# S5 input products on 32 rows of the array each, into four banks, and the S5 output sums in a bank of the second chunk set

## The diff under test

The four input products of a part stand on 32 rows of the array each, with weights and data on the same 32 partitions, and each writes to a bank of its own, banks 4 to 7; before, two stood on 64 rows each at a time and wrote halves of banks 4 and 5. ScalarE evicts the four banks with one instruction in place of two. As the input products now use bank 6, the output sums of tiles 0 to 2 move to bank 2, which is one of chunk set 1; those of tile 3 stay in bank 6. The first product of a tile's output sums comes one unit or more later (after steps 24, 43, 61 and 78 in place of 22, 39, 58 and 76). It waits until the chunk before has been drained from set 1, and the next chunk in set 1 waits until VectorE has evicted the output sums (`s_y`). The input products of tile 0 move from the end of the first gate round into the second (after its units 1 and 3).

```diff
-    PS = [ctx.enter_context(nc.psum_tensor(f"ps{i}", [P, 512], F32)) for i in range(8)]
+    PS = [ctx.enter_context(nc.psum_tensor(f"ps{i}", [P, 512], F32)) for i in range(4)]
+    ps_rest = ctx.enter_context(nc.psum_tensor("ps_rest", [P, 4, 512], F32))
+    PS += [ps_rest[:, i] for i in range(4)]
+    S5_IN = ps_rest[:, :, 0:S]
+    def s5_out(t):
+        return (PS[6] if t == S5_TILES - 1 else PS[2])[:, 0:S]
...
-            if u in (36, 38):
-                s5_input(0, u // 38)
         def s5_input(t, part):
             if part == 0:
                 pe.wait_ge(s_in[t % 2], 32 * (t // 2 + 1))
-                pe.wait_ge(sem["g_x_copied"], 1)
+                if t == 0:
+                    pe.wait_ge(sem["g_x_copied"], 1)
+                    pe.wait_ge(sem["hn_var"], 2)
             if t or part:
                 pe.wait_ge(sem["s_bu"], 2 * t + part)
-            for ii in (0, 2, 1, 3):
-                rows = slice(64 * (ii // 2), 64 * (ii // 2) + 64)
-                m = mm(PS[4 + ii // 2][:, (ii % 2) * S:(ii % 2 + 1) * S], span(S5_B[t % 2] + 2 * part, ii * P, P)[rows],
-                       T(40 + t)[rows], start=ii % 2 == 0)
+            for ii in range(4):
+                rows = quad(ii)
+                m = mm(S5_IN[:, ii], span(S5_B[t % 2] + 2 * part, ii * P, P)[rows], T(40 + t)[rows])
             m.then_inc(sem["s_bu_psum"], 1)
         def s5_product(t, part):
             if part == 0:
                 pe.wait_ge(s_c[t % 2], 16 * (t // 2 + 1))
-                if t == 0:
-                    pe.wait_ge(sem["hn_var"], 2)
+                if t < S5_TILES - 1:
+                    pe.wait_ge(drained[1], H_GATE + 4 + (S5_SLOT[t][15] + 1) // 10 + 1)
                 else:
-                    pe.wait_ge(sem["s_y"], t)
+                    pe.wait_ge(sem["s_bu"], 2 * S5_TILES)
...
-                m = mm(PS[6][own:own + 2 * S5_CH, 0:S], ...
+                m = mm(s5_out(t)[own:own + 2 * S5_CH], ...
...
         def s5_steps(g):
+            if g in (1, 3):
+                s5_input(0, g // 3)
             for t in range(S5_TILES):
                 slot = S5_SLOT[t]
-                if g == slot[12] + 2:
+                if g == slot[15] + 1:
                     s5_product(t, 0)
...
+                for t in range(S5_TILES - 1):
+                    if 40 * (i - 1) + 10 * n <= S5_SLOT[t][15] + 1 < 40 * (i - 1) + 10 * n + UA:
+                        pe.wait_ge(sem["s_y"], t + 1)
                 token_chunk(R, 10 * n + UA, H + n, 1, hid_hi[:, 0], hid_lo[:, 0], UB, between=steps)
...
-            for b in range(2):
-                m = copy(BU[part][:, 2 * b:2 * b + 2], halves(PS[4 + b][:]))
-            m.then_inc(sem["s_bu"], 1)
+            copy(BU[part], S5_IN).then_inc(sem["s_bu"], 1)
...
-            stt(T(40 + t), T(40 + t), vec("s5_d_2", t), PS[6][:, 0:S], ALU.mult, ALU.add).then_inc(sem["s_y"], 1)
+            stt(T(40 + t), T(40 + t), vec("s5_d_2", t), s5_out(t), ALU.mult, ALU.add).then_inc(sem["s_y"], 1)
```

More of the change, by code:

```diff
@@ L1211, in s5_product @@
                 own = 2 * S5_CH * ii
-                m = mm(PS[6][own:own + 2 * S5_CH, 0:S], span(S5_C[t % 2] + 2 * part, ii * P + own, 2 * S5_CH), ROT[part][:, ii],
+                m = mm(s5_out(t)[own:own + 2 * S5_CH], span(S5_C[t % 2] + 2 * part, ii * P + own, 2 * S5_CH), ROT[part][:, ii],
                        start=part == 0, stop=part == 1)
@@ L1872, in gla_steps @@
                 head_squares(0, 44)
-            if u == 39:
-                s5_evict(0, 1)
             if u == 38:
@@ L1886, in s5_evict @@
                     act.wait_ge(sem["s_first"], t)
-            for b in range(2):
-                m = copy(BU[part][:, 2 * b:2 * b + 2], halves(PS[4 + b][:]))
-            m.then_inc(sem["s_bu"], 1)
+            copy(BU[part], S5_IN).then_inc(sem["s_bu"], 1)
         def s5_steps(g):
+            if g in (2, 4):
+                s5_evict(0, g // 4)
             for t in range(1, S5_TILES):
@@ L1920, in _ @@
                     copy(hid_hi[:, 0], T(source, FT)).then_inc(sem["op_hi"], 1)
-                if (i, j) == (0, 37):
-                    s5_evict(0, 0)
                 if j % 10 == 7:
```

## The program it belongs to

```python
# S5 branch: u is 256 tokens x 32 groups x 16 channels, 64 states per group
bu_re = jnp.einsum('sgc,gpc->sgp', us, bb_re)      # input products
bu_im = jnp.einsum('sgc,gpc->sgp', us, bb_im)
_, _, xr, xi = lax.associative_scan(combine, (ar, ai, bu_re, bu_im), axis=0)
y = (jnp.einsum('sgp,gcp->sgc', xr, c_re) - jnp.einsum('sgp,gcp->sgc', xi, c_im)
     + d_skip * us)                                # output sums
z = jax.nn.gelu(y)
o_d = z * jax.nn.sigmoid(z @ s5_glu_w + s5_glu_b)

branches = (o_a, o_b, o_c, o_d)
merged = [jax.nn.sigmoid(h @ w_gate[i] + b_gate[i]) * (branches[i] @ w_branch[i])
          for i in range(4)]
```

## Baseline

| what | value |
|---|---|
| median of 3 runs | 2586.43 us (2584.71 to 2587.82) |
| span of the profiled execution | 2583.7 us |
| TensorE matmul (PE) busy | 2564.6 us, 99% of the span |
| VectorE (DVE) busy | 2003.3 us, 78% |
| ScalarE (ACT) busy | 1369.5 us, 53% |
| chain that ended last | PE 92%, DVE 4%, ACT 1%, DMA 1% |
| mean granted TensorE clock | 0.999 of full speed |

### Profiler output for the unedited kernel

How to read it: one execution, slowest core, us unless ns; L and a number is a source line. 1 busy time by engine, 2 the same in 40 slices (tenths; PEclk the granted TensorE clock), 3 DMA queues, 4 the chain that set the end, 5 groups by cost and what they waited for, 6 DMA issues and landing times.

```text
span 2583.7 us, 34752 instructions
## 1 busy us (share of the span) xinstructions
PE 2564.6 (99%) x12080; PEld 2129.4 (82%) x12080; DVE 2003.3 (78%) x2580; ACT 1369.5 (53%) x1809; POOL 252.5 (10%) x312
## 2 busy tenths in 40 slices
PE   9999999999999999999999999999999999999998
PEld 8888888888888887888888777888788888888887
DVE  6898788788878889876686888787856666666898
ACT  6545566656665656455556444444644444444444
POOL 0021022223222000080000000000000000000000
PEclk9999999999999999999999999999999999999999
DMA  9667788878787986756555775799566666666785
GB/s 319 227 216 253 228 278 265 282 256 309 255 288 252 318 275 211 265 172 224 174 178 168 254 242 195 247 313 319 175 205 194 192 192 194 193 191 192 259 299 191
DMA packets 278364, 611.08 MB, mean 237 GB/s; under 512 B 19916, under 2 KB 21136, under 8 KB 276336
## 3 DMA queue, kind: packets, MB, share of 16 engines
q1 hardware_dynamic: 273696, 583.53, 69.2%
q0 software_dynamic: 4416, 26.13, 2.8%
q10 hardware_dynamic: 144, 0.01, 0.0%
HBM read 599.08 MB, written 11.29 MB: 236 GB/s over the span
## 4 chain that ended last, share of the span: by engine, by line
PE 92%; DVE 4%; ACT 1%; DMA 1%; issue 1%; SPq 0%; DVEq 0%; ACTq 0%
PE ps L670 92%; DMA w_raw<-in_w_in 1%; DVE w_lo L2111 1%; DVE arena L2106 1%; ACT w_hi L1338 1%; PE ps L807 0%; DVE arena L3104 0%; DMA w_raw<-in_ffn_w_out 0%; PE ps L828 0%; DVE arena L2132 0%; DVE x L2132 0%; ACT arena L1379 0%; PE ps L1254 0%; DVE x L2106 0%; DVE mod_parts L2254 0%
## 5 line engine op out<-in xcount | busy, mean ns | idle before, releaser
L1338 ACT ACTIVATE w_hi<-w_raw 128x1024 fp32r<-128x1024 f32 (+1 forms) x898 | 948.3, 1057 | 1135.5 <-PE ps L670 1037.4
L2111 DVE TENSOR_TENSOR w_lo<-w_raw,w_hi 128x1024 fp32r<-128x1024 f32 x809 | 1001.3, 1240 | 473.0 <-ACT w_hi L1338 468.8
L670 PE MATMUL ps<-w_hi,hop_part 128*128 128x512 f32 x4264 | 1334.2, 391 | 3.2 <-DVE w_lo L2111 2.0
L670 PEld LDWEIGHTS ps<-w_hi,hop_part 128*128 128x128 f32 x4264 | 800.3, 188 | 176.4 <-issue 5.1
L670 PE MATMUL ps<-w_lo,hop_part 128*128 128x512 f32 x2132 | 829.6, 389 | 0.0
L670 PEld LDWEIGHTS ps<-w_lo,hop_part 128*128 128x128 f32 x2132 | 400.3, 188 | 81.5
L670 PE MATMUL ps<-w_hi,hid_hi_part 128*128 128x512 f32 x992 | 387.1, 390 | 0.0
L670 PE MATMUL ps<-w_lo,hid_hi_part 128*128 128x512 f32 x992 | 386.0, 389 | 0.0
L670 PE MATMUL ps<-w_hi,hid_lo_part 128*128 128x512 f32 x992 | 386.0, 389 | 0.0
L2106 DVE SCALAR_TENSOR_TENSOR arena<-arena,cs 128x768 f32<-128x768 f32 x240 | 245.9, 1025 | 0.3
L670 PE MATMUL ps<-hop_part,w_hi 128*128 128x512 f32 (+1 forms) x992 | 236.1, 380 | 2.0 <-ACT w_hi L1338 1.1
(11 more groups left out here) (335 smaller groups left out, 1352.5 us busy)
## 6 DMA issues: line engine op xcount, KB each, us to landing
arena<-in_ada_w SPq DMA_DIRECT2D x256, 384.0 KB, 5.2
w_raw<-in_ffn_w_in SPq DMA_DIRECT2D x176, 512.0 KB, 4.4
w_raw<-in_w_up SPq DMA_DIRECT2D x128, 512.0 KB, 4.3
w_raw<-in_w_down SPq DMA_DIRECT2D x128, 512.0 KB, 4.9
w_raw<-in_w_gate SPq DMA_DIRECT2D x128, 512.0 KB, 4.4
w_raw<-in_ffn_w_out SPq DMA_DIRECT2D x88, 512.0 KB, 4.5
w_raw<-in_w_out SPq DMA_DIRECT2D x64, 512.0 KB, 5.3
w_raw<-in_wide_columns SPq DMA_DIRECT2D x64, 512.0 KB, 4.1
```

The lines of the kernel that those rows point to most:

```text
L670: return nc.tensor.matmul(o, w, r, start=start, stop=stop, skip_group_check=True)
L1338: return nc.scalar.activation(o, i, ACT.Copy, scale=scale)
L2111: V.tensor_tensor(w_lo[:, j % LEAD, :, 0:cols], w_raw[:, j % RAW, :, 0:cols], w_hi[:, j % LEAD, :, 0:cols].bitcast(F32), ALU.subtract).the ...
```

## On the chip

New time over old: 1.0020, so close to no change.

The changed kernel takes 2590.95 us (median of 20 runs, 2589.23 to 2592.8) against 2585.84 us (median of 20 runs, 2584.4 to 2587.82) for the kernel before: a ratio of 1.0020, with a 95% interval of 1.0014 to 1.0026. It is 5.1 us slower.

A forecast was written before the change was run, and what follows sets the result against it. The prediction took TensorE to bound the kernel: 5.9 us lost to waits against 3.9 us gained made 2.0 us on 2586.4, so 2588.4 us, range 2585.5 to 2592.5 us.

The forecast's parts named there:

- this case: Faster side: if the stalls at the branch chunks were absent, about 2582.5 us, still within 0.2%.
- That TensorE's time sets the end: TensorE, busy 99% of the span, shows no wait through the gate rounds; every microsecond added or removed there moves the end.
- The gain: Input products on four row groups overlap like four column groups: eight parts save 0.49 us each, 3.9 us in all.
- The waits: Branch chunks at units 28 and 48 wait for VectorE's evictions of tiles 0 and 1: 4.3 and 1.6 us lost.
- The third eviction: Tile 2's eviction of output sums comes four units ahead of its chunk and costs nothing.
- the fall of the clock: After the 4.3 us idle, about 4 us of matmuls at half speed lose 4 us more: 2592.4 us; slower had 0.20.

The follow-up runs named there:

- a fill of 3.29 us: Changed kernel with 14 identity matmuls run by TensorE before it waits for tile 0's eviction: 2588.8 us, ratio 1.0010 to the kernel before.

## Afterwards

### Why the prediction was right about the waits and short in its sum

The main cause of the 5.1 us is a wait that the move of the output sums brought in. TensorE may not start a branch chunk in the second chunk set until VectorE has evicted the output sums that now stand in one of its banks, and VectorE's eviction was left at a step too late for that: TensorE stood idle for 4.2 us at the first such chunk and 1.5 us at the second. With the eviction put two steps earlier, and nothing else touched, both waits were gone and the kernel took 2582.22 us, against 2586.12 us for the kernel before in the same runs; the change as it was made took 2590.95 us, against 2585.84 us for the kernel before. So 8.7 us came back, and the change became a gain of 0.15% (ratio 0.9985, 0.9976 to 0.9994). The forecast had named this case too: without the waits about 2582.5 us.

Step by step:

- **That TensorE's time sets the end.** Right. The spared matmul time and both waits moved the end by about their own size: with the input products (and their evictions) back on 64 rows the kernel took 2594.51 us, 3.6 us more than the changed kernel, where the traces show eight groups of input products of 0.42 us each, 3.4 us.
- **The gain, forecast as 3.9 us.** Right in kind, a little too large. The forecast took the output products' 0.64 us for eight records (128x32 weights) as what four row groups would need. They needed 0.71 us (32x128 weights), in place of 1.13 us on 64 rows, so each of the eight groups saved 0.42 us, not 0.49 us: 3.4 us in all. The Trainium skill's page "TensorEngine Tiling (Array Packing)", section "Key Properties", says that different tiles can load weights and multiply in parallel; the trace agrees, as two tiles at a time took 1.13 us and four took 0.71 us, though that is not half.
- **The waits, forecast as 4.3 and 1.6 us.** Right. The starts of the two chunks came 4.34 and 1.68 us later than the matmul before them allowed. They could be read before the change, because the eviction's place on VectorE did not change: it hangs on the end of the same unit after which the chunk is due, through ScalarE's copy (1.06 us), VectorE's split (1.23 us), a task (1.22 us) and the eviction (0.48 us). At the second of the three evictions one more unit, 2.7 us, lies in between, which leaves 1.6 us of it. The third eviction, four units ahead of its chunk, caused no wait, as forecast.
The sum by the measured terms: 4.34 + 1.68 + 1.6 - 8 x 0.42 = 4.3 us, and the two restarts add 0.1 us each, as the first matmul of each chunk takes 0.31 to 0.34 us to the next one in place of 0.23: 4.5 us. From the first gate round to the end of the S5 branch's part of the gate stage the lag grew by 4.65 us. The rest of the 5.2 us in the span lies elsewhere: 0.31 us stood there ahead of all that the change moved, and 0.5 us came in the fourth gate round, where ten units took 28.63 us in place of 28.09 us with an idle time of 0.26 us that no engine released (28.09 us again in the kernel with the early eviction); some 0.3 us were won back behind it. What caused these stays open; one profiled execution cannot tell them from the spread of single runs.

The forecast was 2.0 us slower, and it became 5.1 us. Of the 3.1 us between them the clock is 1.6 us, the smaller gain 0.6 us, the restarts 0.2 us and the longer waits 0.1 us. The range (2585.5 to 2592.5 us) held the result because its upper end allowed for the fall of the clock, at more than its price.

### What to carry to other kernels

A wait that is added for a shared bank is priced before it is built: find where the releasing instruction stands on its own engine, follow what that instruction itself waits for, and compare its end with the time at which the waiting engine would arrive. Where the release hangs on the end of the very unit that the waiter has just finished, the chain of engines is a gap on the path, and moving the release earlier can be worth more than the saving that made the bank shared: here 8.7 us against 3.4 us. To the length of a wait on TensorE add what a fall of its clock may cost afterwards: here 1.6 us behind 4.2 us of idle time, and nothing behind 1.5 us.

### What the runs showed of the hardware that was not expected

The same idle time of 4.19 us lowered the clock at different moments. In the changed kernel it was still 1.00 in every stretch of the idle time; the first matmuls came 0.34 and 0.24 us apart, and only then, about 0.6 us after work had started again, did it go to 0.50, for some 3 us. With the products back on 64 rows it fell while TensorE was still idle, about 0.2 us before the first matmul at 1491.98 us, which then took 0.80 us in place of 0.50 (view of stretches of that kernel, columns as above):

```profile
1491.60:1491.70 0.10, 0.00 (x0) 0.00 (x0) 0.10 (x1) 0.00 (x0) 0.00 (x0) 1.00 0.95 369
1491.70:1491.80 0.10, 0.00 (x0) 0.00 (x0) 0.10 (x1) 0.00 (x0) 0.00 (x0) 0.76 1.16 451
1491.80:1491.90 0.10, 0.00 (x0) 0.00 (x0) 0.10 (x1) 0.00 (x0) 0.00 (x0) 0.50 1.07 410
```

So an unchanged clock during a wait does not show that the wait left it alone; the matmuls behind it have to be looked at too. The idle time of 1.5 us before unit 48 did not lower it in any of the three kernels that had it, nor did 1.07 us behind a fill of 3.29 us.

Four row groups of 32 do not run as fast as four column groups of 32 over the same number of records: 0.71 against 0.64 us for eight, with 256 columns streamed in each. The records of the weight loads differ likewise, 182 ns for one of 32x128 and 108 ns for one of 128x32; the row groups also write to four banks and the column groups to one. Which of the two makes the difference was not tried.
